# Three attentions: softmax weights normalised by GpSimd and turned by plain transposes, all in head pairs

**Profiler page.** How to read it: one execution, slowest core, us unless ns; L and a number is a source line. 1 busy time by engine, 2 the same in 40 slices (tenths; PEclk the granted TensorE clock), 3 DMA queues, 4 the chain that set the end, 5 groups by cost and what they waited for, 6 DMA issues and landing times.

```text
span 3047.7 us, 44078 instructions
## 1 busy us (share of the span) xinstructions
PE 2888.9 (95%) x18932; PEld 2613.2 (86%) x18932; DVE 1773.0 (58%) x2512; ACT 1121.0 (37%) x1471; POOL 0.2 (0%) x4
## 2 busy tenths in 40 slices
PE   8997998998999899799999988999998999989898
PEld 8997998998999799788888867888887888865898
DVE  6657666765455577665456454654556555563554
ACT  4434444444444444332223343321223212253443
POOL 0000000000000000000000000000000000000000
PEclk9999999999999899899999999999999999998999
DMA  7663565666544266453443401344344344231452
GB/s 252 219 196 125 166 201 173 206 216 211 163 138 130 83 209 200 144 164 113 152 132 118 111 28 56 125 132 158 114 149 138 111 152 142 84 114 34 153 181 97
DMA packets 410168, 440.94 MB, mean 145 GB/s; under 512 B 20402, under 2 KB 371574, under 8 KB 409846
## 3 DMA queue, kind: packets, MB, share of 16 engines
q1 hardware_dynamic: 409830, 437.67, 44.9%
q10 hardware_dynamic: 144, 0.46, 0.0%
HBM read 433.11 MB, written 4.98 MB: 144 GB/s over the span
## 4 chain that ended last, share of the span: by engine, by line
PE 87%; DVE 7%; ACT 4%; issue 2%; DMA 0%; DVEq 0%; ACTq 0%; SPq 0%
PE bank L264 86%; ACT hi L864 1%; DVE lo L1419 1%; PE bank L275 1%; DVE in_lo L1525 1%; DVE x L1575 0%; ACT tmp L908 0%; ACT in_hi L898 0%; DVE tmp L1514 0%; DVE tmp L1553 0%; DVE tmp L1714 0%; DVE stat L1499 0%; DVE stat L1501 0%; ACT stat L886 0%; ACT stat L888 0%
## 5 line engine op out<-in xcount | busy, mean ns | idle before, releaser
L264 PE MATMUL bank<-in_hi,hi 128*128 128x256 f32 (+1 forms) x3688 | 1184.4, 321 | 70.5 <-DVE in_lo L1525 36.9
L264 PE MATMUL bank<-in_lo,hi 128*128 128x256 f32 (+1 forms) x3688 | 1175.0, 319 | 0.0
L264 PE MATMUL bank<-in_hi,lo 128*128 128x256 f32 (+1 forms) x3688 | 1174.8, 319 | 0.0
L1419 DVE TENSOR_TENSOR lo<-raw,hi 128x2048 fp32r<-128x2048 f32 (+5 forms) x360 | 768.2, 2139 | 492.5 <-ACT hi L864 492.1
L864 ACT ACTIVATE hi<-raw 128x2048 fp32r<-128x2048 f32 (+5 forms) x360 | 643.0, 1789 | 674.1 <-PE bank L264 674.0
L264 PEld LDWEIGHTS bank<-in_hi,hi 128*128 128x128 f32 x3688 | 713.1, 193 | 127.5 <-issue 37.6
L264 PEld LDWEIGHTS bank<-in_hi,lo 128*128 128x128 f32 x3688 | 713.4, 193 | 45.1
L264 PEld LDWEIGHTS bank<-in_lo,hi 128*128 128x128 f32 x3688 | 713.8, 194 | 44.1
L264 PE MATMUL bank<-h_hi,hi 128*128 128x256 f32 (+1 forms) x1548 | 493.0, 318 | 13.0 <-DVE h_lo L1790 6.3
L264 PE MATMUL bank<-h_hi,lo 128*128 128x256 f32 (+1 forms) x1548 | 490.0, 317 | 0.0
L264 PE MATMUL bank<-h_lo,hi 128*128 128x256 f32 (+1 forms) x1548 | 489.9, 316 | 0.0
(11 more groups left out here) (152 smaller groups left out, 1866.2 us busy)
## 6 DMA issues: line engine op xcount, KB each, us to landing
raw<-in_ffn_w_gate SPq DMA_DIRECT2D x88, 1024.0 KB, 5.4
raw<-in_ffn_w_up SPq DMA_DIRECT2D x88, 1024.0 KB, 5.4
raw<-in_ada_w SPq DMA_DIRECT2D x72, 1024.0 KB, 5.2
raw<-in_ffn_w_down SPq DMA_DIRECT2D x61, 1024.0 KB, 5.2
raw<-in_attn_w_qkv SPq DMA_DIRECT2D x36, 1024.0 KB, 5.0
raw<-in_ffn_w_down SPq DMA_DIRECT2D x20, 768.0 KB, 4.8
raw<-in_ab_w_in SPq DMA_DIRECT2D x8, 1024.0 KB, 5.6
raw<-in_ffn_w_down SPq DMA_DIRECT2D x12, 512.0 KB, 3.9
```

Source lines behind the costliest of these rows:

```text
L264: done = self.q.e.matmul(out, lhs, rhs, start=start, stop=stop)
L1419: self.q.e.tensor_tensor(lo[:, 0:n], raw[:, 0:n], hi[:, 0:n].bitcast(F32), ALU.subtract).then_inc(*self.mark("lo_split", ("lo", j)))
```

**Old kernel.**

| | us |
|---|---|
| median of 3 runs (lowest, highest) | 3047.51 (3046.64, 3050.39) |
| profiled execution: its own time, span of the trace | 3049.58, 3047.7 |
| TensorE matmul busy | 2888.9 (95%) |
| VectorE busy | 1773.0 (58%) |
| ScalarE busy | 1121.0 (37%) |
| GpSimd busy | 0.2 |

**Reference program.**

```python
def _dilated_attention_mixer(...):      # 3 groups of 16 heads of 64, ALiBi bias, 512 columns of scores a head
    ...
def neighbourhood_attention(...):       # 8 heads of 64; latents see 256 + 256 keys, context tokens see 256
    ...
    p = jax.nn.softmax(jnp.concatenate([s_win, s_ctx], axis=-1), axis=-1).astype(v.dtype)
    ...
def mla_block_attention(q_nope, q_rope, k_nope, k_rope, v):   # 8 heads, 128 + 64 rotary, 512 keys
    ...
        s = (jnp.einsum('bqhd,bkhd->bhqk', qn_b, k_nope, preferred_element_type=jnp.float32)
             + jnp.einsum('bqhr,bkr->bhqk', qr_b, k_rope, preferred_element_type=jnp.float32)) * scale
        p = jax.nn.softmax(s, axis=-1).astype(v.dtype)
        return jnp.einsum('bhqk,bkhd->bqhd', p, v)
```

**Patch.** GpSimd gets a program of its own: it multiplies each head's exponentials in place by the reciprocal of their sum. The turn becomes a transpose through the identity in all three attentions, and the diagonals go. The reduction over scores writes the negated maximum itself. A slot's order on TensorE becomes turn, score, multiply values. The latent attention is rewritten to the same slots: items of two heads and 128 queries, the scale moved into the copies of the queries, values as the stationary operand so that outputs come out turned (the transposes of rows go), its first two slots around the two units of the value projection. All three attentions keep one bank for outputs, so the ring has seven.

```diff
@@ class Pe @@
     def attend_slot(self, att, slot, scores, values):
         tag = att.tag
-        for i in att.due(slot, 0):
-            banks = [self.bank("scores", tag, i, j) for j in range(2)]
-            scores(att.items[i], banks, [("full", ("scores", tag, i, j)) for j in range(2)])
         for i in att.due(slot, 2):
             n_p = att.keys[i] // P
             for j in range(2):
                 ps = self.bank("turned", tag, i, j)
-                self.q.wait_ge(*self.at("diagonal", tag, i, j))
+                self.q.wait_ge(*self.at("normal", tag, i, j))
                 for c in range(n_p):
-                    self.mm(ps[:, c * P:(c + 1) * P], att.weights[(2 * i + j) % 4][:, c * P:(c + 1) * P],
-                            att.diagonal(i, j), True, True,
-                            *([("full", ("turned", tag, i, j))] if c == n_p - 1 else ()))
+                    self.transpose(ps[:, c * P:(c + 1) * P], att.weights[(2 * i + j) % 4][:, c * P:(c + 1) * P],
+                                   *([("full", ("turned", tag, i, j))] if c == n_p - 1 else ()))
+        for i in att.due(slot, 0):
+            banks = [self.bank("scores", tag, i, j) for j in range(2)]
+            scores(att.items[i], banks, [("full", ("scores", tag, i, j)) for j in range(2)])
         for i in att.due(slot, 3):
             group, place, places = att.groups[i]
             if place == 0:
-                self.bank("attended", tag, group, alone=att.alone[group % len(att.alone)])
+                self.bank("attended", tag, group, alone=7)
...
@@ fourier_na_mixer: the ring @@
             if place == 5:
-                self.ring.remove(6)
                 self.ring.remove(7)
...
-        self.ring += [6, 7]
+        self.ring.append(7)
...
@@ mla_mixer of class Pe @@
-        self.value_rows(("mla",), a["mla_w_uv_2"][0], lambda c: (b["ckv_hi"], b["ckv_lo"]), 4)
-        self.q.wait_ge(*self.at("free", ("v", "mla", 512, 3)))
-        self.q.wait_ge(*self.at("kr_done"))
-        self.q.wait_ge(*self.at("qr", MLA_HEADS // 2 - 1))
-
-        def scores(item, ps, event):
-            t, h = item
-            r = (h % 2) * ROPE
-            self.mm(ps[:, 0:n], b["qn"][:, h, t * P:(t + 1) * P], b["kn"][:, h, :], True, False)
-            self.mm(ps[:, 0:n], b["qr"][r:r + ROPE, h // 2, t * P:(t + 1) * P], b["kr"][r:r + ROPE, :],
-                    False, True, event)
-
-        def values(item):
-            h = item[1]
-            return [b["v"][:, c, h * P:(h + 1) * P] for c in range(4)]
-
-        self.attend("mla", self.k.mla_items(), scores, lambda item: 4, P, values)
-        self.turn_rows("mla", 2, DC, ("mla", 15))
+        att = self.k.mla_attention()
+        def scores(item, banks, events):
+            pair, t = item
+            tok = slice(t * P, (t + 1) * P)
+            self.q.wait_ge(*self.at("free", ("uk", 2 * pair + 1)))
+            self.q.wait_ge(*self.at("kr_done"))
+            self.q.wait_ge(*self.at("qr", pair))
+            for j, h in enumerate((2 * pair, 2 * pair + 1)):
+                self.mm(banks[j][:, 0:n], b["qn"][:, h, tok], b["kn"][:, h, :], True, False)
+            for j in range(2):
+                r = slice(j * ROPE, (j + 1) * ROPE)
+                self.mm(banks[j][:, 0:n], b["qr"][r, pair, tok], b["kr"][r, :], False, True, events[j])
+
+        def values(item, i, out, place, events):
+            pair, t = item
+            self.q.wait_ge(*self.at("free", ("v", "mla", 512 * (pair // 2), 3)))
+            for j, h in enumerate((2 * pair, 2 * pair + 1)):
+                for c in range(4):
+                    self.mm(out[:, j * S + t * P:j * S + t * P + P], b["v"][:, c, h * P:(h + 1) * P],
+                            att.turned[(2 * i + j) % 4][:, c * P:(c + 1) * P], c == 0, c == 3,
+                            *(events if c == 3 and j == 1 else ()))
+
+        slots = iter(range(att.slots))
+
+        def attend():
+            self.attend_slot(att, next(slots), scores, values)
+
+        self.ring.remove(7)
+        attend()
+        self.value_rows(("mla",), a["mla_w_uv_2"][0], lambda c: (b["ckv_hi"], b["ckv_lo"]), 4, attend)
+        for slot in slots:
+            self.attend_slot(att, slot, scores, values)
+        self.ring.append(7)
...
@@ attend_slot of class Dve @@
-                self.q.e.tensor_reduce(att.soft(i, j, 0), ps[:, 0:n], AX_X, ALU.max).then_inc(
-                    *self.mark("peak", ("peak", tag, i, j)))
-                self.q.wait_ge(*self.at("peak", tag, i, j))
-                self.q.e.tensor_scalar(att.soft(i, j, 1), att.soft(i, j, 0), -scale, None, ALU.mult).then_inc(
+                self.q.e.tensor_reduce(att.soft(i, j, 1), ps[:, 0:n], AX_X, ALU.max, negate=True).then_inc(
                     *self.mark("neg_peak", ("neg_peak", tag, i, j)))
...
-                self.q.wait_ge(*self.at("inverse", tag, i, j))
-                if i > 1:
-                    self.q.wait_ge(*self.at("full", ("turned", tag, i - 2, j)))
-                self.q.e.tensor_scalar(att.diagonal(i, j), self.m["ident"][:, :], att.soft(i, j, 3), None,
-                                       ALU.mult).then_inc(*self.mark("diagonal", ("diagonal", tag, i, j)))
...
+class Pool:
...
+    def normalise(self, att):
+        for i, n in enumerate(att.keys):
+            for j in range(2):
+                p = att.weights[(2 * i + j) % 4][:, 0:n]
+                self.q.wait_ge(*self.at("inverse", att.tag, i, j))
+                self.q.e.tensor_scalar(p, p, att.soft(i, j, 3), None, ALU.mult).then_inc(
+                    *self.mark("scaled_weights", ("normal", att.tag, i, j)))
+
+    def program(self):
+        self.normalise(self.k.dilated_attention())
+        self.normalise(self.k.na_attention())
+        self.normalise(self.k.mla_attention())
```

More of the change, by code:

```diff
@@ L92, with __init__ @@
 class Attention:
-    def __init__(self, k, tag, items, begin, keys, bufs, groups, alone=(7,)):
+    def __init__(self, k, tag, items, begin, keys, bufs, groups):
         self.tag, self.items, self.begin, self.keys, self.groups = tag, items, begin, keys, groups
         self.weights, self.turned, self.k = bufs[0:4], bufs[4:8], k
-        self.slots, self.alone = max(begin) + 4, alone
+        self.slots = max(begin) + 4
     def due(self, slot, after):
@@ L107, in soft @@
         return self.k.m["soft"][:, what, at:at + 1]
-    def diagonal(self, i, j):
-        at = (2 * i + j) % 4
-        return self.k.m["exp"][:, at * P:(at + 1) * P]
 class Shared:
@@ L162, in groups @@
         return [(0, FC)] if FC <= room else [(0, room), (room, FC)]
-    def attention_buffers(self):
-        buf = self.m["tmp"][:, 2048:4096].rearrange("p (i n) -> p i n", i=4)
-        return buf, [buf[:, 0, :], buf[:, 1, :], self.m["exp"][:, :]]
     def dilated_buffers(self, hq):
@@ L193, in na_attention @@
         return Attention(self, "na", items, list(range(16)), [self.na_keys(t)[1] for _, t in items], bufs,
-                         [(c, t, 4) for c, t in items], (6, 7))
+                         [(c, t, 4) for c, t in items])
     def na_keys(self, t):
@@ L218, in mla, with mla_attention @@
         }
-    def mla_items(self):
-        return [(t, h) for t in range(2) for h in range(MLA_HEADS)]
+    def mla_attention(self):
+        items = [(pair, t) for pair in range(MLA_HEADS // 2) for t in range(2)]
+        return Attention(self, "mla", items, list(range(8)), [512] * 8,
+                         [self.m["tmp"][:, i * 512:(i + 1) * 512] for i in range(8)],
+                         [(pair, t, 2) for pair, t in items])
 class Pe:
@@ L549, in attend_slot, with value_rows @@
             values(att.items[i], i, self.k.ps("attended", tag, group), place, events)
[L551 to L560, removed]
+    def value_rows(self, tag, w_dram, x, n_tiles, behind=None):
         n_k, n = w_dram.shape[0] // P, w_dram.shape[1]
@@ L575, in value_rows @@
                             *(events if c == n_k - 1 else ()))
+            if behind:
+                behind()
     def dilated_mixer(self, epoch):
@@ L1097, in pool_mixer, with attend_slot @@
         self.h_free = [("full", ("pool_out", DC - 1))]
[L1099 to L1121, removed]
+    def attend_slot(self, att, slot, attended):
         tag = att.tag
@@ L1128, in attend_slot @@
                 self.q.e.activation(att.weights[(2 * i + j) % 4][:, 0:n], self.k.ps("scores", tag, i, j)[:, 0:n],
-                                    ACT.Exp, bias=att.soft(i, j, 1), scale=scale,
+                                    ACT.Exp, bias=att.soft(i, j, 1),
                                     accum_out=att.soft(i, j, 2)).then_inc(
@@ L1143, in attend_slot, with value_rows @@
                 attended(group)
[L1145 to L1154, removed]
+    def value_rows(self, tag, k_rows, n, n_tiles, dst, behind=None):
         width = min(UNIT // (k_rows // P), 512, n)
@@ L1186, in dilated_mixer @@
                     self.project(quad, keep)
-                    self.attend_slot(att, slot, True, 1.0, attended)
```

(119 more changed lines are left out.)

**Forecast.** TensorE was taken to bound all three attentions. Gains of 29 (turns), 11 (latent attention) and 5 us (bank waits), less 6 us for GpSimd's pass, made 39 us: 3009 us, range 2997 to 3026.

**Outcome.** The edit hardly moved the run time (+0.44%).

The changed kernel takes 3061.03 us (median of 4 runs, 3059.25 to 3063.22), the kernel before 3047.35 us beside it: ratio 1.0044, 95% interval 1.0032 to 1.0056. It is 13.7 us slower.

What follows compares the result with a forecast made beforehand.

Steps and rivals of the forecast that it cites:

- latency of its own: Bare slots at the stages' ends: GpSimd's pass, put between exponential and turn, costs perhaps 6 us; projections hide it in full slots.
- The rest of the sum: All three attentions: the gains without the charge for GpSimd's pass, 29 + 11 + 5 us.
- 29 for the turns: Dilated and neighbourhood stages: 224 chunks turned by plain transpose, 0.12 instead of 0.25 us each, remove 29 us.
- 11 for the latent attention: Latent attention: paired rotary products 8 us, dropped row transposes about 2 us, some waits at both ends; together 11 us.
- 5 for waits for a bank: Neighbourhood stage: turning first and a seventh bank return about half of 10.1 us waiting for the exponential that frees a bank.
- The estimate: GpSimd's pass: 0.7 to 1.5 us, estimated from VectorE's 0.69 us for a pass over 128x512.
- The rival that was named: GpSimd pass of some 5 us stretches neighbourhood slots to 160 us, latent to 80: about 3085 us; slower given 0.04.
- rotary products that run side by side: Latent attention: two rotary products on 64 rows each overlap, about 1 us less for each of eight pairs, 8 us.
- left out of the sum: Start of the latent attention: slow clock, 0.54 granted for 17 us, left as it was, with no gain counted.

**Why the prediction was wrong.**

**Main cause of the measured time.** The change loses on TensorE's waits, and on the lower clock that was granted beside them, more than it saves in products: from the kernel before to the changed one, TensorE's idle time in the three attentions rose by 30.5 us (20.64 to 51.18) and its busy time fell by 16.8 us only (424.8 to 408.0). The reciprocals are behind the next item's reductions in VectorE's list, as they always were; the change made the turn TensorE's first work in a slot, and put a GpSimd pass of 1.57 us a head between reciprocal and turn. So scores, reductions, reciprocals, GpSimd and turn form one serial ring in every slot that no projection fills. In the changed kernel TensorE waited 47.9 us for GpSimd; with the reciprocals alone moved ahead of the reductions it waited 8.4 us, and the kernel took 2991.68 us instead of 3061.03 (3047.35 before the change). With TensorE's order alone put back (score, turn, values) it took 3006.35 us, without the pass 3005.65 us. Each of the three edits takes 55 to 69 us off, so the loss comes from the three together, and not from any one of them.

**The step that failed: GpSimd's pass was charged as latency of its own, some 6 us in the bare slots (those that no projection fills); it cost 55.4 us.** That is the difference between the changed kernel and the same without the pass, 3061.03 against 3005.65 us. The rest of the sum came out near: without the pass, its weights left unnormalised, the kernel is 41.7 us faster than before, with 14.7 us of waits for the reciprocals in it, where 45 us were forecast (29 for the turns, 11 for the latent attention, 5 for waits for a bank). The pass was taken to lie between an item's exponentials and its turn, one slot later, and to be hidden wherever projections fill the slots. The hiding held: none of the waits for GpSimd fell between 798 and 985 us, where projections stand between the dilated attention's slots. In the bare slots the path was wrong. What decides is when it may begin: behind the reductions over the next item's scores. Between those scores and the turn lie only the value products, 2.05 us in the latent attention, against 1.29 us of reductions, 0.2 us of reciprocals and two passes of 1.57 us. In the latent attention, which had been counted as a gain of 11 us, the slot came to 9.79 us where two heads had taken 6.78 us before and where 5.64 us sufficed with the reciprocals moved. Of the 4.15 us between the last two, 2.10 are waits before the two turns (1.12 + 0.98) and 1.65 are scores at a lower clock (4.52 us at 0.62 granted, 2.87 at 1.00).

**The pass's length.** The estimate was 0.7 to 1.5 us; it measured 1.57 us on 128x512. That was not the error: at this same length the kernel is the fastest of all once the reciprocals stand in front. The rival that was named, a pass of some 5 us that would bring 3085 us, did not occur: the kernel came out slower, as that rival had it, by another mechanism.

**What was right.** TensorE bounds the stages, and its products did shrink. Between the kernel before and the one with the reciprocals moved, its busy time in the three stages falls from 424.8 to 381.9 us, 42.9 us, against 40 us forecast (29 for cheaper turns, 11 for the latent attention). That the sums meet so closely is partly luck. In the dilated and neighbourhood stage, where the turns were to give 29 (28 by the unrounded prices), busy time fell by 12.7 + 11.3 = 24 us, though a turn had about the price forecast: eight chunks took 0.88 us (2720.61 to 2721.49) against 1.98 before. Why is open. In the latent stage busy time fell by 18.9 us, where 11 were forecast; some 8 us of that are the clock's by an estimate, (1 - 0.54) x 17: it was granted at 0.54 for 17 us before, and at 1.00 over the whole stage with the reciprocals moved. Scores of a head pair take 2.87 us (2721.49 to 2724.36) instead of 2 x 2.00, 9 us for the eight pairs, as forecast for rotary products that run side by side.

**The clock, left out of the sum.** TensorE's granted clock has two levels here, 1.2 and 2.4 GHz; a figure such as 0.89 is the mean over a stretch, as a share of the higher. The latent stage was granted 0.89 before, and the prediction left that as it was. The clock moved both ways: with the changed kernel the three stages were granted 0.95, 0.91 and 0.88, and with the reciprocals moved 0.98, 0.99 and 1.00. For the same instructions TensorE's busy time differs by 26.1 us between these two, beside 39.5 us of idle time: two fifths of the difference of 65.6 us in the stages. Both kernels turn by the same transposes, so it is not these that lower it. With the order of the slot put back (14.8 us of waits for GpSimd), or without the pass (14.7 us for the reciprocals), the waits were shorter and the clock was back at 0.98 to 1.00 as well. No run set the clock apart from the waits, so that the one brings the other is argued from the changed kernel and the three edits of it, not shown.

**The waits for a bank.** The 10.1 us of waits in the neighbourhood attention for an exponential that frees a bank were expected to fall by half, by turning first and by the seventh bank. In the changed kernel 1.0 us is left, at the turn; with the order of the slot put back and seven banks kept 3.3 us, and with the reciprocals moved, in the fastest kernel, 0.2 us. So it does not need the slower pace; the seventh bank was not tried alone.

**What to carry to other kernels.**

An engine that runs a list in order makes a cheap instruction as late as whatever stands in front of it. Before an engine is put into a chain, follow its input back to the instruction that makes it, and see which wait stands ahead of that one in its own list: here 0.2 us of reciprocals waited for the next item's scores. When the order of one engine is turned around, the orders of the others have to be read again with it, and the slack is the work between the two ends on the bounding engine (2.05 us here), not the count of slots between them. A wait of the bounding engine may not be the whole price: here TensorE's busy time differed by 26 us with the clock, beside 39.5 us of idle time.

**What the runs showed of the hardware.**

GpSimd's multiplication by a column of scalars, in place, took 1.56 to 1.57 us on 128x512 and 0.92 us on 128x256, by their difference 2.5 ns a column. The Trainium skill (GPSIMD Engine Reference, section 3.1) gives 769 ns for 512 elements of a tight loop as the best case; this instruction took twice that.

Two of the pairs of passes took longer, 4.78 and 5.13 us instead of 3.11, and in both a pass began while one of VectorE's subtractions over 128x2048 was running. The second, in the latent attention of the changed kernel:

```profile
2749.76 2.27 DVE L1381 TENSOR_TENSOR lo<-raw,hi 128x2048 fp32r<-128x2048 f32 x1
2749.88 5.13 POOL L2044 TENSOR_SCALAR tmp<-tmp,soft 128x512 f32<-128x512 f32 x2 [903.27 <-DVE soft L1788]
```

The first pass of that pair took 3.59 us, 2.02 us more than usual, about what was left of the subtraction when it began (2752.03 - 2749.88 = 2.15 us). In the other pair (neighbourhood attention) the first pass began 0.41 us ahead of the subtraction and took its usual 1.57 us, the subtraction 2.42 instead of the usual 2.29 us, and the second pass, begun while VectorE was still at work, 3.24 us. With the order of the slot put back both late passes came again, 3.58 and 3.24 us. With the reciprocals moved ahead no pass exceeded 1.57 us, and none began during such a subtraction.

The other way round it cost next to nothing. Twelve times in the dilated attention of the changed kernel a subtraction began while a pass was running, with 0.55 to 0.83 us of it still to go, and both took their usual time:

```profile
951.94 1.57 POOL L2044 TENSOR_SCALAR tmp<-tmp,soft 128x512 f32<-128x512 f32 x1
...
952.68 2.29 DVE L1381 TENSOR_TENSOR lo<-raw,hi 128x2048 fp32r<-128x2048 f32 x1 [1.70 <-ACT hi L841]
```

The Trainium skill (SBUF — State Buffer, section "SBUF: two separate sides") has it that a VectorE instruction with two SBUF inputs and a GpSimd instruction that reads SBUF exclude each other, whichever began first holding a shared pair of ports to its end. The late passes agree with it; the subtractions that were not held up behind a running pass do not, as far as GpSimd's rough spans tell. Two late pairs are too few to explain the result.
